# Three condition vectors moved from VectorE columns to TensorE row products

## The chip, the cores and the metric

The kernel runs on all 8 cores of one Trainium2 chip, one program on every core, without exchange between the cores. Each core computes 32 of the 256 output tokens. The metric is the device time of the slowest core in microseconds (us).

## The reference, cut to what matters

A two-layer decoder trunk. Sixteen condition vectors are computed from one input vector and used as shift, scale and gate of the norms and residuals:

```python
cond = (silu(c) @ w_cond + b_cond).reshape(B, 16, 1024)      # w_cond: 1024 x 16384, f32
# layer 0: norm, shift/scale, S5 mixer, gate; norm, shift/scale, PEER experts, gate
# shared K/V from the stream after layer 0
# layer 1:
h = modulate(rmsnorm(x, norm_mix[1]), m[0], m[1])
x = x + m[2] * window_attention(h, k, v, w_q, sinks, w_o)
h = modulate(rmsnorm(x, norm_ffn[1]), m[3], m[4])
x = x + m[5] * peer(h)                                       # vector 11
out = modulate(rmsnorm(x, final_norm), cond[14], cond[15])   # vectors 14 and 15

def peer(h):   # per token and head: top 16 of 128 x 128 experts
    ids, gates = route(h)
    act = gelu(einsum(h, u_tab[ids])) * gates
    return einsum(act, v_tab[ids])
```

The weights of the condition alone are 64 MB. Each core reads all of them.

## The kernel before, in words

**Token groups.** A core needs 160 tokens of layer 0 (its own 32 and the 128 before them, which its attention window sees), in five groups of 32 tokens, and then its own 32 tokens in layer 1 as a sixth group (`SEEN = 5`). For each group VectorE finds the experts (`route`), GpSimd gathers their rows of the u table and then of the v table (32 gathers of 128 rows of 1024 numbers each, 512 KB per gather), VectorE multiplies the u rows with the tokens (`dots`, 32 instructions), ScalarE applies gelu, VectorE spreads the weights (`weigh`), and TensorE sums the weighted v rows (`expert_sum`; "V sum" here). The gathers land in 13 slots of 512 KB in the tile `big` and go round: a slot is gathered into again once its row was used.

**Condition columns.** The 16 vectors are 128 columns of 128 numbers in the tile `cond`. Sixteen columns (two vectors) come at the start from TensorE: a block of 128 rows of `w_cond` is multiplied with a narrow padded `silu(c)` (`c_pad`), and eight blocks add up to one vector as a row, which is then turned into columns (`first_block`, `first_vector`). The other 112 come from VectorE: a load of 512 KB brings 128 rows of the transposed weights, and one instruction multiplies them with `silu(c)` in every partition and adds up along the row (L899, `cond_column`). 43 of these stand early; 69 are late columns: 25 in the phases of layer 0 (`PHASE_COLS`) and 44 after. Before, those 44 stand in VectorE's program thus: 6 ahead of the copy `half_out(4)`, which reads the last V sum of layer 0; 6 after the norm of the shared K/V, ahead of `keys_turned`; 8 and 5 after the softmax; 4 and 1 around the second norm and peer_q1; 4 within the dots of the sixth group; 10 behind its weighing, during its V sum.

**Order and queues.** The order on each engine is written out by hand, and each engine works its own program in order. SyncE (SP) issues all plain loads from one program, in order, with a wait ahead of each load whose slot must be free: the columns go round seven slots (`load_column`, L533, waiting for the column that used the slot), the rows of w_kv and of the first half of w_o go into eight chain slots (`load_chain`), and the second half of w_o and all of peer_q1 (the twelve late rows, L547) go into gather slots as the last V sum of layer 0 frees them. Before, SyncE's order there is: rows of w_kv, four columns, four rows of w_o, twelve columns, twelve late rows, 32 columns, of which the last eight go into chain slots. GpSimd issues the gathers (L618) from a queue of its own. In the queue tables q0 holds GpSimd's gathers and q1 the loads of SyncE.

**Layer 1 on the own tokens.** After the last V sum of layer 0 (L1648): copy of the sum by ScalarE and VectorE (L806, L1232), turn (L1665), residual, norm, shared K/V for the last 32 tokens (L1704, L1708), its copy (L817), turned keys (`keys_turned`, L1272 to L1276; L1716), scores (L1786), softmax, attention (L1793 to L1802), w_o (L1734, `own_parts`), residual, norm, peer_q1 (L1734), its turn (L1665) and copy (L1416), expert scores (L1610), `route`, `dots` (L1214), `weigh` (L1222, L1224), V sum, final norm and output.

## Time and profile before

| | |
|---|---|
| time, median of 3 runs | 1072.99 us (1070.25 to 1075.24) |
| the profiled execution's own time | 1072.59 us |
| its span on the slowest core (core 7) | 1070.8 us |
| spans of the cores 4, 5, 6 | 1059.3, 1069.2, 1065.1 us |
| spans of the cores 0 to 3 | 984.3 to 1015.6 us |
| TensorE matmuls, busy | 571.1 us, 53% |
| VectorE, busy | 632.5 us, 59% |
| ScalarE, busy | 140.5 us, 13% |
| GpSimd, busy | 491.8 us, 46% |
| DMA | 304.91 MB, 285 GB/s over the span |

The span runs from the first to the last instruction of the slowest core; the device time has a little around it. The first cores have fewer tokens before them, and gather less. Times within the profile are counted from the span's start. A busy share is a mean over stages with different limits. The stages from about 800 us on are those of the change: the last V sum of layer 0 until 876 us, the serial work of layer 1 from there to the route of its experts at 935 us, the gathers and dots until 1004 us, the last V sum until 1061 us.

### The profile page before, as it was taken

To read this page: it belongs to the slowest core of one execution; us is meant where nothing else is said; L and a number is where in the kernel's file an instruction comes from. 1 tells how busy PE (TensorE), PEld (TensorE's weight loads), DVE (VectorE), ACT (ScalarE), POOL (GpSimd) and SP (SyncE) were. 2 spreads that over 40 slices of the span, in tenths; PEclk is the share of its full clock that TensorE was granted. 3 is DMA by queue.
4 is the path that set the end of the run, shared out by engine and by line. 5 is a ranking of instruction groups with operands and counts; after the bars stand their busy time and mean duration, and the time that the engine had idled before them with its cause. 6 is when DMAs were issued, how large, how long until landed. Compare 5 with 4: busy or idle time off the path is not lost.

```text
span 1070.8 us, 10615 instructions; the slowest of 8 cores (984.3 to 1070.8 us)
## 1 busy us (share of the span) xinstructions
PE 571.1 (53%) x3784; PEld 281.2 (26%) x3784; DVE 632.5 (59%) x1404; ACT 140.5 (13%) x275; POOL 491.8 (46%) x401
## 2 busy tenths in 40 slices
PE   3579886779103960378029610864045855600387
PEld 1358776677101220112013100211011113300112
DVE  5796576373878237851758277911793018688901
ACT  3863101021101000110001000000000002210000
POOL 2010000000687577665877567852677200058870
PEclk9779757778556985699559965898569995855698
DMA  8644027999999999999999999999989976889894
GB/s 272 217 141 150 29 99 237 339 318 302 328 327 323 317 333 314 333 320 331 337 334 320 330 325 329 310 333 323 330 288 313 327 290 204 293 289 333 269 299 181
DMA packets 85012, 304.91 MB, mean 285 GB/s; under 512 B 10592, under 2 KB 11232, under 8 KB 84576
## 3 DMA queue, kind: packets, MB, share of 16 engines
q0 software_dynamic: 55296, 200.30, 57.1%
q1 hardware_dynamic: 28368, 102.17, 28.2%
q10 hardware_dynamic: 1296, 1.77, 0.6%
q8 instruction: 30, 0.49, 0.2%
q14 instruction: 22, 0.18, 0.0%
HBM read 305.12 MB, written 0.13 MB: 285 GB/s over the span
## 4 chain that ended last, share of the span: by engine, by line
DMA 39%; PE 25%; issue 16%; DVE 11%; POOL 6%; ACT 2%; ACTq 0%; POOLq 0%; DVEq 0%
DMA big<-u_tab,big 19%; DMA big<-v_tab,big 16%; PE upper L1648 7%; POOL big L618 6%; PE lower L1450 5%; PE lower L1523 3%; PE inner L1535 2%; DMA ring<-w_glu 2%; DMA ring<-w_out 1%; PE upper L1568 1%; DVE pT_before L1214 1%; PE upper L1563 1%; DVE big L1214 1%; PE inner L1665 1%; PE inner L1610 1%
## 5 line engine op out<-in xcount | busy, mean ns | idle before, releaser
L1648 PE MATMUL upper<-big 128*32 128x512 f32 x768 | 292.2, 636 | 338.7 <-DVE big L1224 274.9
L618 POOL DMA_INDIRECT big<-u_tab,big x192 | 244.1, 1271 | 419.8 <-DVE big L1194 210.2
L618 POOL DMA_INDIRECT big<-v_tab,big x192 | 234.0, 1219 | 84.2 <-issue 41.8
L1648 PEld LDWEIGHTS upper<-big 128*32 128x32 f32 x768 | 66.5, 114 | 556.0 <-DVE big L1224 276.9
L1214 DVE SCALAR_TENSOR_TENSOR big<-big 128x1024 bf16<-128x1024 f32 x96 | 117.5, 1224 | 150.9 <-DMA big<-u_tab,big 149.8
L1214 DVE SCALAR_TENSOR_TENSOR pT_before<-big 128x1024 bf16<-128x1024 f32 x96 | 117.4, 1223 | 34.5 <-DMA big<-u_tab,big 33.6
L1450 PE MATMUL lower<-big,ring 128*128 128x160 f32 x384 | 71.4, 354 | 23.1 <-DMA ring<-w_glu 11.7
L1450 PEld LDWEIGHTS lower<-big,ring 128*128 128x128 f32 x384 | 66.4, 231 | 28.8 <-issue 21.6
L1232 DVE COPY big<-upper 128x512 f32<-128x512 f32 x2 | 1.4, 692 | 102.8 <-PE upper L1648 102.8
L899 DVE SCALAR_TENSOR_TENSOR big<-big,c_row 128x1024 f32<-128x1024 f32 x38 | 45.3, 1220 | 13.6 <-DMA big<-w_cond 13.5
L899 DVE SCALAR_TENSOR_TENSOR cond_late<-cond_late,c_row 128x1024 f32<-128x1024 f32 x34 | 40.1, 1220 | 4.0 <-DMA cond_late<-w_cond 3.9
L806 ACT COPY big<-upper 128x512 f32<-128x512 f32 x10 | 5.5, 588 | 275.9 <-PE upper L1648 275.9
L899 DVE SCALAR_TENSOR_TENSOR cring<-cring,c_row 128x1024 f32<-128x1024 f32 x30 | 35.6, 1222 | 3.6 <-DMA cring<-w_cond 3.6
L1523 PE MATMUL lower<-big,ring 128*128 128x256 f32 x128 | 33.0, 423 | 4.3 <-DVE big L1071 4.3
L798 ACT ACTIVATE act_gelu<-big 128x32 f32<-128x32 f32 x6 | 1.4, 229 | 242.4 <-DVE pT_before L1214 242.4
L1523 PEld LDWEIGHTS lower<-big,ring 128*128 128x128 f32 x128 | 27.0, 214 | 9.0 <-issue 4.4
L1535 PE MATMUL inner<-big 32*128 32x64 f32 x512 | 23.9, 347 | 2.3 <-issue 2.3
L1632 PE MATMUL inner<-ident,big 128*128 128x128 f32 x96 | 14.4, 312 | 16.9 <-ACT big L780 16.9
L1535 PEld LDWEIGHTS inner<-big 32*128 32x128 f32 x512 | 22.3, 256 | 3.6 <-issue 3.2
L1472 PE MATMUL inner<-big,c_pad 128*32 128x512 f32 x64 | 15.2, 819 | 14.3 <-DMA big<-w_cond 14.3
L1665 PE MATMUL inner<-big 128*128 128x32 f32 x128 | 15.8, 277 | 8.4 <-ACT big L806 4.7
L1665 PEld LDWEIGHTS inner<-big 128*128 128x128 f32 x128 | 14.9, 191 | 15.6 <-ACT big L806 8.3
(292 smaller groups left out, 683.9 us busy)
## 6 DMA issues: line engine op xcount, KB each, us to landing
big<-w_cond SPq DMA_DIRECT2D x54, 512.0 KB, 11.5
cond_late<-w_cond SPq DMA_DIRECT2D x34, 512.0 KB, 11.2
cring<-w_cond SPq DMA_DIRECT2D x30, 512.0 KB, 10.5
ring<-w_in SPq DMA_DIRECT2D x8, 512.0 KB, 6.6
ring<-w_glu SPq DMA_DIRECT2D x8, 512.0 KB, 6.8
ring<-w_out SPq DMA_DIRECT2D x8, 512.0 KB, 14.1
ring<-peer_wq SPq DMA_DIRECT2D x8, 512.0 KB, 9.3
big<-peer_wq SPq DMA_DIRECT2D x8, 512.0 KB, 8.9
```

The lines of the kernel that those rows point to most:

```text
L618: nc.gpsimd.indirect_dma_start(gathered[:, n % GATHERS], None, (U_TAB if table == "u" else V_TAB)[g // SEEN], bass.IndirectOffsetOnAxis(id ...
L899: v.scalar_tensor_tensor(blk, blk, 1.0, c_row[:], ALU.mult, ALU.mult, accum_out=cond[:, col:col + 1])\
L1214: v.scalar_tensor_tensor(dump[count % 2], gathered[:, k], 1.0, h_tok[:, g % 2], ALU.mult, ALU.mult, accum_out=act_sum[:, g % 2, s:s + 1]). ...
L1450: last = mm(bank[m % 2][:, 0:KEYS_N], ring[:, (AT[name] + m) % 4, kc], src[:, kc], start=kc == 0, stop=kc == KC - 1)
L1472: last = mm(bank[4 + n][at:at + 32, :], c_pad[:, kc], cond0[i % len(cond0)][:, half * 512:half * 512 + 512], start=kc < 2, stop=kc >= KC - 2)
L1523: last = mm(bank[m % 2][:, 0:T], ring[:, m % 4, kc], h0[:, kc], start=kc == 0, stop=kc == KC - 1)
L1535: last = mm(bank[2 + q][:, c * STEPS_N:c * STEPS_N + STEPS_N], into_state[rows, i, ch, c], uT[rows, ch, i], start=i == 0, stop=i == STEP - 1)
L1563: mm(out[32 * q:32 * q + 32, cols], c_wide[:, s + 1, c, 4 * ch + q], seen_state[ch % 2][:, c, q], start=c == 0, stop=False)
L1568: last = mm(out[rows, cols], direct[rows, ch, s - i], uT[rows, ch, i, FIRST_OUT:STEPS_N], start=False, stop=i == s)
L1632: last = mm(bank[TOK_BANKS[ch // 4]][:, (ch % 4) * P:(ch % 4) * P + P], sq_part[:, ch], ident[:], start=True, stop=True)
L1648: done = mm(bank[SUM_BANKS[half]][part, :], spread[:, g % 2, s], gathered[:, k, half * 512:half * 512 + 512], start=s < QUAD, stop=s >= EX ...
L1665: last = mm(dst[:, ch * OWN:ch * OWN + OWN], src[:, ch * P:ch * P + P], select, start=True, stop=True)
```

## The change

The last three condition vectors (11, 14 and 15; 24 columns) are no longer VectorE columns. Their weights are loaded as 24 row blocks of 512 KB (`w_cond0` grows from 16 to 40 blocks, `w_cond` shrinks by 24), and TensorE multiplies each block with `c_pad`, two products of 512 columns per block (`last_blocks`): five between the attention's scores and its softmax result, one and two around the second norm, sixteen after the expert scores of the sixth group. ScalarE copies each finished row out of PSUM (`last_row_out`), TensorE turns it (`last_vector`), and VectorE adds the bias to all three once.

The other 20 of the 44 columns all stand ahead of `half_out(4)`, which reads the last V sum of layer 0. Bias and scale for the second norm follow them there.

SyncE's order changes with this: after the four rows of w_o come 20 columns, then the first seven row blocks (into the seven column slots as they come free), then the twelve late rows, then 17 row blocks, of which eight go into chain slots after w_kv and w_o were used, and nine into column slots after earlier blocks were multiplied.

`c_pad` gets memory of its own, the two small tiles of the norm move into `own_mask`, and w_o's products go to other PSUM banks (6 and 7 instead of 4 and 5).

```diff
+        def last_place(n):
+            if n < COND_SLOTS:
+                return late_place(COLUMNS_N + n)
+            if n < COND_SLOTS + CHAIN_SLOTS:
+                k = n - COND_SLOTS
+                return chain_slot[k], s_chain[k], 16 * 3
+            return late_place(COLUMNS_N + n - CHAIN_SLOTS)
...
+            def load_last(n):
+                slot, arrived, _ = last_place(n)
+                j = n - COND_SLOTS
+                if j < 0:
+                    sp.wait_ge(s_cdone, COLUMNS_N + j + 1 + FIRST_COLS - PE_COLS)
+                elif j < CHAIN_SLOTS:
+                    sp.wait_ge(s_used, CHAIN_AT["w_kv"] + j + 1 if j < 4 else CHAIN_AT["w_o"] + j - 4 + 1)
+                else:
+                    sp.wait_ge(s_lpe, j - CHAIN_SLOTS + 1 if j < CHAIN_SLOTS + COND_SLOTS else n - COND_SLOTS + 1)
+                sp.dma_start(slot, w_cond0[PE_COLS + n]).then_inc(arrived, 16)
...
             load_rows("w_o", range(4))
-            load_columns(12)
+            load_columns(COLUMNS_N - column)
+            for n in range(COND_SLOTS):
+                load_last(n)
             for i in range(len(LATE_ROWS)):
                 load_late(i)
-            load_columns(32)
+            for n in range(COND_SLOTS, LAST_ROWS):
+                load_last(n)
...
+            def last_row_out(n):
+                act.wait_ge(s_lpe, KC * n + KC)
+                nc.scalar.copy(last_rows[:, n], bank[LAST_BANK[n]][:, :]).then_inc(s_lrow, 1)
...
             part_norm(3, OWN)
+            last_row_out(0)
             act.wait_ge(*done("peer_q1"))
...
             exp_gates(SEEN)
+            last_row_out(1)
+            last_row_out(2)
             gelu_experts(SEEN)
...
             late_columns(PHASE_COLS[SEEN - 1])
-            late_columns(3)
-            late_columns(3)
+            late_columns(COLUMNS_N - column)
+            cond_bias(4)
+            scales(FFN1)
+            st.sync()
             half_out(SEEN - 1, SUM_BANKS, *summed(SEEN - 1))
...
-            late_columns(6)
             keys_turned(1, OWN, (s_kvown, 1), KT_BANK)
...
-            late_columns(5)
-            late_columns(3)
-            cond_bias(4)
-            scales(FFN1)
-            st.sync()
-            late_columns(5)
-            half_out(SEEN, TOK_BANKS, *done("w_o"))
+            half_out(SEEN, SUM_BANKS, *done("w_o"))
...
-            late_columns(4)
...
-            late_columns(1)
             route(SEEN)
-            dots(SEEN, lambda s: late_columns(s % 4 // 3 if s >= 16 else 0))
+            dots(SEEN)
             weigh(SEEN)
-            for a in range(0, EXPERT_SLOTS, 8):
-                late_columns((2, 3, 3, 2)[a // 8])
-            cond_bias(5)
+            dve.wait_ge(s_lvec, 3)
+            do(v.tensor_tensor(cond[:, P - LAST_ROWS:P], bank[TURN_BANK][:, 256:256 + LAST_ROWS], bcond[:, P - LAST_ROWS:P],
+                               ALU.add))
             scales(FINAL)
...
+            def last_blocks(count):
+                nonlocal last_n
+                for _ in range(count):
+                    slot, arrived, uses = last_place(last_n)
+                    pe.wait_ge(arrived, uses)
+                    kc = last_n % KC
+                    for half in range(2):
+                        at = 32 * (kc % 2 + 2 * half)
+                        done = mm(bank[LAST_BANK[last_n // KC]][at:at + 32, :], c_pad[:, kc], slot[:, half * 512:half * 512 + 512],
+                                  start=kc < 2, stop=kc >= KC - 2)
+                    done.then_inc(s_lpe, 1)
+                    last_n += 1
+
+            def last_vector(n):
+                pe.wait_ge(s_lrow, n + 1)
+                for c in range(4):
+                    done = mm(bank[TURN_BANK][:, 256 + n * KC + c:256 + n * KC + c + 5:4], last_rows[:, n, c * P:c * P + P],
+                              halves[:], start=True, stop=True)
+                done.then_inc(s_lvec, 1)
...
+            last_blocks(5)
             pe.wait_ge(s_pn, 1)
...
-            own_parts("w_o", h_own, TOK_BANKS)
+            own_parts("w_o", h_own, SUM_BANKS)
             turn_sum(SEEN)
+            last_blocks(1)
             part_squares(3, OWN)
+            last_blocks(2)
             pe.wait_ge(s_hf, 1)
...
+            pe.wait_ge(s_lrow, 1)
             scores(SEEN)
+            last_blocks(LAST_ROWS - KC)
+            for n in range(3):
+                last_vector(n)
             expert_sum(SEEN)
```

## Rows read from the trace of the kernel before

**Rows 1.** The page, part 4: the chain that ended last, by engine.

```profile
DMA 39%; PE 25%; issue 16%; DVE 11%; POOL 6%; ACT 2%; ACTq 0%; POOLq 0%; DVEq 0%
```

**Rows 2.** Windows: length; busy PE, PEld, DVE, ACT, POOL; PE clock, DMA share, GB/s.

```profile
805.00:830.00 25.00, 13.19 (x32) 2.39 (x27) 7.41 (x14) 0.00 (x0) 18.57 (x17) 1.00 0.98 319
...
960.00:985.00 25.00, 0.00 (x0) 0.00 (x0) 19.16 (x33) 0.00 (x0) 20.93 (x16) 0.50 0.99 328
985.00:1000.00 15.00, 0.00 (x0) 0.00 (x0) 14.58 (x26) 0.00 (x0) 13.11 (x8) 0.50 0.91 302
1000.00:1020.00 20.00, 12.34 (x32) 3.27 (x32) 16.78 (x30) 0.23 (x1) 17.08 (x11) 0.76 0.81 257
1020.00:1057.00 37.00, 33.06 (x87) 7.64 (x86) 0.00 (x0) 0.00 (x0) 20.79 (x21) 1.00 0.97 325
```

**Rows 3.** DMA queues (packets, MB, share): first 810 to 830, then 805 to 873.

```profile
q0 software_dynamic: 897, 3.15, 53.3%
q1 hardware_dynamic: 880, 3.21, 45.3%
...
q0 software_dynamic: 3662, 12.90, 59.3%
q1 hardware_dynamic: 2660, 9.73, 39.1%
```

**Rows 4.** Chain of waits: start, length, piece; a late V row.

```profile
845.12 28.61 DMA big<-v_tab,big
```

**Rows 5.** Timeline of TensorE in the V sum: start, length, instruction [idle before].

```profile
800.75 6.02 PE L1648 MATMUL upper<-big 128*32 128x512 f32 x24 [4.06 <-DVE big L1224]
...
830.24 1.90 PE L1648 MATMUL upper<-big 128*32 128x512 f32 x4 [1.76 <-DMA big<-v_tab,big]
```

**Rows 6.** Timeline of SyncE's issues, 801 to 853.

```profile
801.86 2.62 SPq L533 DMA_DIRECT2D cring<-w_cond  x3
...
846.75 4.69 SPq L547 DMA_DIRECT2D big<-w_o  x4
```

**Rows 7.** Timeline of VectorE at the end of that V sum.

```profile
875.72 0.69 DVE L1232 COPY big<-upper 128x512 f32<-128x512 f32 x1 [59.75 <-PE upper L1648]
```

**Rows 8.** Timelines of ScalarE and VectorE ahead of the turned keys.

```profile
888.65 0.36 ACT L817 COPY vN<-lower 32x256 f32<-32x256 f32 x1 [1.14 <-PE lower L1708]
...
890.00 0.41 DVE L1272 TENSOR_TENSOR big<-lower,big 32x256 f32<-32x256 f32 x1
```

**Rows 9.** Timeline of VectorE: copies of w_o's sum and of peer_q1.

```profile
915.86 0.69 DVE L1232 COPY big<-inner 128x512 f32<-128x512 f32 x1
...
932.29 0.42 DVE L1416 COPY big<-inner 128x256 f32<-128x256 f32 x1 [4.44 <-PE inner L1665]
```

**Rows 10.** Windows of TensorE: length, busy, clock, DMA share, GB/s; attention, then w_o.

```profile
900.00:910.00 10.00, 8.49 (x40) 0.50 0.69 228
910.50:913.90 3.40, 3.40 (x20) 0.50 0.99 296
914.00:915.75 1.75, 1.75 (x20) 1.00 1.03 421
```

**Rows 11.** Timeline of TensorE: pauses before softmax result, peer_q1 and last V sum.

```profile
900.29 0.48 PE L1793 MATMUL lower<-ident,probs 128*128 128x128 f32 x1 [5.19 <-DVE probs L1400]
...
923.33 5.72 PE L1734 MATMUL lower<-big 128*32 128x512 f32 x32 [2.15 <-DVE big L1263]
...
1006.27 9.20 PE L1648 MATMUL upper<-big 128*32 128x512 f32 x24 [70.42 <-DVE big L1224]
```

**Rows 12.** Lines by form, GpSimd: first 985 to 1018.5, then 1018.5 to 1047.

```profile
L618 POOL DMA_INDIRECT big<-v_tab,big x10 | 17.7, 1768 | 2.7 <-issue 2.7
...
L618 POOL DMA_INDIRECT big<-v_tab,big x23 | 23.8, 1035 | 6.2 <-issue 5.4 <-PE upper L1648 0.8
```

**Rows 13.** Timeline of VectorE between the last dot and the weighing.

```profile
1003.63 1.21 DVE L899 SCALAR_TENSOR_TENSOR cring<-cring,c_row 128x1024 f32<-128x1024 f32 x1
...
1004.77 0.18 DVE L1222 TENSOR_TENSOR act_gelu<-act_gelu,big 128x32 f32<-128x32 f32 x1
```

More of the change, by code:

```diff
@@ L107 @@
 PHASE_COLS = (0, 5, 8, 8, 4)
+LAST_ROWS = 3 * KC
+LAST_BANK = (4, 0, 1)
 COND_AT = {}
@@ L158, in build @@
         halves = sb("halves", [P, 2])
+        c_pad = sb("c_pad", [P, KC, 32])
         big = sb("big", [P, 32768])
@@ L253, in build @@
         q_tok = area(0, D)
+        last_rows = area(1024, 3, 512)
         s5_mem = ExitStack()
@@ L264, in build @@
         decay = sb("decay", [P, 2, 4, STEPS_N], c=s5_mem)
-        c_pad = sb("c_pad", [P, KC, 32], c=s5_mem)
         norm0 = sb("norm0", [P, 2, T], c=s5_mem)
@@ L305, in build @@
         dump = [pT[0].rearrange("p a b -> p (a b)").bitcast(BF16), pT[1].rearrange("p a b -> p (a b)").bitcast(BF16)]
-        std_part = sb("std_part", [P, P])
-        rstd_part = sb("rstd_part", [P, P])
+        std_part, rstd_part = own_mask[:, 0:P], own_mask[:, P:2 * P]
         rowm, nrowm, rsum, esink = (area(32008 + 4 * k, 4) for k in range(4))
@@ L423, in build @@
         s_final = sem("s_final")
+        s_lpe = sem("s_lpe")
+        s_lrow = sem("s_lrow")
+        s_lvec = sem("s_lvec")
         s_out = sem("s_out")
@@ L463, in build @@
         KV_BANK, KT_BANK, SCORE_BANK, TURN_BANK, TOK_BANKS, SUM_BANKS = 0, 1, 2, 3, (4, 5), (6, 7)
+        COLUMNS_N = P - FIRST_COLS - LAST_ROWS
         def late_place(i):
-            j = i - (P - FIRST_COLS - CHAIN_SLOTS)
-            if j >= 0:
-                return chain_slot[j], s_chain[j], 16 * 3
             k = (i - EARLY_COLS) % COND_SLOTS
             return cond_slot[k], s_cond[k], 16 * ((i - EARLY_COLS) // COND_SLOTS + 1)
+        def last_place(n):
[5 more added lines that the diff above has]
+            return late_place(COLUMNS_N + n - CHAIN_SLOTS)
         block = ctx.enter_context(nc.Block())
@@ L527, in load_column @@
                 slot, arrived, _ = late_place(i)
-                if i >= P - FIRST_COLS - CHAIN_SLOTS:
-                    j = i - (P - FIRST_COLS - CHAIN_SLOTS)
-                    sp.wait_ge(s_used, CHAIN_AT["w_kv"] + j + 1 if j < 4 else CHAIN_AT["w_o"] + j - 4 + 1)
-                elif i - EARLY_COLS >= COND_SLOTS:
+                if i - EARLY_COLS >= COND_SLOTS:
                     sp.wait_ge(s_cdone, i - COND_SLOTS + 1 + FIRST_COLS - PE_COLS)
                 sp.dma_start(slot, w_cond[i]).then_inc(arrived, 16)
+            def load_last(n):
[8 more added lines that the diff above has]
+                sp.dma_start(slot, w_cond0[PE_COLS + n]).then_inc(arrived, 16)
             def load_chain(name, m):
@@ L875, in _ @@
             nc.scalar.copy(h_own[:], bank[2][:, 0:KC * OWN].rearrange("p (a t) -> p a t", a=KC)).then_inc(s_oev, 1)
-            tokens_out(SEEN, TOK_BANKS, *done("w_o"))
+            tokens_out(SEEN, SUM_BANKS, *done("w_o"))
             part_norm(3, OWN)
+            last_row_out(0)
             act.wait_ge(*done("peer_q1"))
@@ L1736, in own_parts @@
                     last.then_inc(s_used, 1)
+            last_n = 0
+            def last_blocks(count):
[16 more added lines that the diff above has]
+                done.then_inc(s_lvec, 1)
             pe.wait_ge(s_hfull, KC)
@@ L1896, in lay_out @@
         "time_d": np.ascontiguousarray(np.broadcast_to(np.arange(STEPS_N, dtype=f), (P, STEPS_N))),
-        "w_cond0": np.ascontiguousarray(w_cond.reshape(KC, P, 16, D)[:, :, 0:2].transpose(2, 0, 1, 3)).reshape(16, P, D),
-        "w_cond": np.ascontiguousarray(cond_rows[FIRST_COLS:]),
+        "w_cond0": np.ascontiguousarray(w_cond.reshape(KC, P, 16, D)[:, :, [0, 1, 11, 14, 15]].transpose(2, 0, 1, 3)).reshape(40, P, D),
+        "w_cond": np.ascontiguousarray(cond_rows[FIRST_COLS:P - LAST_ROWS]),
         "w_in": blocks(s5_w_in[0]), "w_glu": blocks(s5_w_glu[0]), "w_out": blocks(s5_w_out[0]),
```

## The prediction

> **What bounds the kernel now.** The page comes first: on the chain that ended last, DMA holds 39% and TensorE 25% [rows 1], and its DMA pieces are gathers of expert rows. The change works from the expert sum of layer 0's last token group to the end, so the windows view is cut there. From 805 to 830 us the DMA engines are 98% busy at 319 GB/s; in layer 1's gathers they run at 328 GB/s (960 to 985), fall to 302 and 257 while VectorE multiplies columns, and return to 325 [rows 2]. Whoever moves a load in these stretches has to ask whom it pushes aside. The queue view answers: with column loads and gathers side by side (810 to 830) the gather queue q0 moved 3.15 MB and SyncE's q1 3.21 MB, half each; from 805 to the last V row q0 moved 12.90 MB and q1 9.73 MB, 0.333 MB/us together [rows 3]. In the chain of waits the last V rows stand as DMA: the one issued at 845.12 landed 28.61 us later, at 873.7 [rows 4]. Last comes the timeline of SyncE, VectorE and TensorE, for what is hidden.
>
> The profiled execution took 1072.59 us (span 1070.8, 1.8 around it), 0.4 us below the median of 1072.99. The sum starts from 1072.6.
>
> **Loads ahead of the last V sum.** Before, SyncE issues nine column loads from 801.86 on, is then silent, and from 846.75 loads the four late rows of w_o and eight of peer_q1 as V rows are consumed [rows 6]. After, it issues 17 columns and the first seven row blocks (24 loads of 512 KB, 0.524 MB each: 12.6 MB) and goes straight on to the twelve late rows (6.3 MB). Seven slots are outstanding throughout, and VectorE, idle here for 59.75 us before its copy [rows 7], frees one at once. So q1 has work until the last V row, and q0 keeps half. Its 12.90 MB need 12.90/0.1575 = 81.9 us at the half rate of 810 to 830, against 68 us: +13.9. At half of the mean rate, 0.1667, they need 77.4: +9.4. I take the middle, rounded up: **+12**. Upper end: TensorE takes four instructions to a row, six rows at 800.75 and the thirteenth at 830.24 [rows 5]; the other 19 at 3.33 us each (0.524/0.1575) end at 893, against 873.7: +19. The lower end of the whole term is 0, if gathers had slack; the 98% busy share speaks against that.
>
> VectorE's 14 more columns here (20 after the four of the phase, instead of six) are 14 x 1.14 = 16 us (start to start, [rows 13]) inside the 59.75 us of waiting: nothing. At half the rate one lands per 3.33 us, the last of 17 after 57 us, near 860. Bias and scale of layer 1's second norm move along, under 1 us in the same cover. About 6 MB of q1's 18.9 MB is left when the V sum ends; at 0.333 that is 18 us, and w_o reaches its first late row where its second half starts, near 914 [rows 10], 38 us after the sum. Half of that cover is unused.
>
> **The serial stretch of layer 1.** VectorE loses 24 columns. Six stand ahead of the turned keys: these start at 890.00, though their last input, ScalarE's copy, was ready at 888.65 + 0.36 = 889.01 [rows 8]: **-1.0**. Thirteen end just as w_o does (the copy of its sum starts at 915.86, with no wait listed), and behind the next four VectorE waits 4.44 us for TensorE [rows 9]; one stands in the wait for the scores. These give nothing by themselves.
>
> TensorE gains 24 blocks of two products. The nearest rows are the w_o and peer_q1 products of the same shape, 128x32 by 512 columns, four TensorE instructions to a row: 20 in 3.40 us at a granted clock of 0.50 (1.2 GHz), 20 in 1.75 us at 1.00 (2.4 GHz) [rows 10], so 0.68 or 0.35 us per block. Five stand before the softmax's end, where TensorE waits 5.19 us [rows 11]: 3.4 us, hidden with 1.8 us to spare. One and two stand around the norm, the two in the 2.15 us before peer_q1, the one in a like wait before it: 1.4 and 0.7 us. Sixteen follow the last scores: 11 us at the lower clock, and two of them wait for loads that reuse their slots; the next TensorE work starts 70.42 us after the scores. Behind the waits: nothing is queued on TensorE but those 16 and three vector turns; ScalarE's first row copy stands before the q copies, which wait for all of peer_q1 anyway, its other two beside the dots; VectorE's wait for the vectors falls behind its weighing, long after them. SyncE's last 17 loads wait for w_kv, w_o and block slots in order, and only the two last can meet a gather.
>
> The blocks may also hold up the clock. peer_q1 took 5.72 us, mostly at 0.50; 32 instructions at 0.0875 us are 2.8. I take **-2** (ends 0 and -2.9), since three blocks now fill the pause that precedes it. From 900 to 910 the attention's transposes and products keep TensorE busy for 8.49 us; half is 4.2, and w_o's first half another 1.65: up to -5.9. I take 0: those 8.49 of 10 us passed at 0.50 throughout [rows 10], and after the five blocks TensorE pauses again.
>
> The Trainium skill (TensorE: Matmul & The Clock Gate, section "What's actually happening") says that the clock is throttled by default and that activity releases it. The row of 900 to 910 shows a busy engine without release; by the rule taken plainly the five blocks earn the 5.9 us, and the sum would be 1070.2; rival (a) holds this case.
>
> **The end.** VectorE's dots of the last group lose four columns, its V sum ten. With columns packed between, a gather's descriptors took GpSimd 1.77 us; without VectorE beside it 1.035 [rows 12]. Against 328 GB/s the stretches 985 to 1000 and 1000 to 1020 miss 15 x 26 + 20 x 71 GB/s = 1.81 MB [rows 2], which is **-5.5** us for a stage that ends with its gathers. Lower end: only the column between the last dot and the weighing, -1.1 (1003.63 to 1004.77) [rows 13]. Upper end -7, both together and a little.
>
> Against this stands a sentence of the Trainium skill (SBUF — State Buffer, section "SBUF: two separate sides"): a VectorE instruction with two SBUF inputs blocks GpSimd only where the GpSimd instruction reads SBUF. No row here tells whether making descriptors does, and 1.77 against 1.035 us says that they are delayed. If it doesn't, VectorE's columns delay nothing, and rival (d) is the outcome.
>
> **Sum.** +12 - 1 - 2 - 5.5 = +3.5: 1076.1 us, **1076**.
>
> **Rivals.**
> (a) The repayment wins, faster: q0 loses only 9.4, the clock stays up from the five blocks on (-5.9 - 2.9), the end gives 7: 1072.6 + 9.4 - 1 - 8.8 - 7 = 1065.2. For it: the clock stands at 0.50 until 913.9 and at 1.00 from 914 on, after w_o's first products of that shape [rows 10]. Against it: the 1.8 us pause after the blocks.
> (b) Slower, by the V rows' pace: with both queues loaded to the end each row takes 3.33 us, q0 ends 19 us late, and no clock is gained: 1072.6 + 19 - 1 - 5.5 = 1085.1. It decides from the point where SyncE has no silence left between columns and late rows. For it: the chain waits for V rows already [rows 4]. Against it: 0.333 MB/us is the mean.
> (c) The loads cost the V sum nothing, because SyncE is held back by its slots or late rows: 1072.6 - 8.5 = 1064.1. Against it: seven free slots kept half of the rate in 810 to 830 [rows 3].
> (d) GpSimd isn't freed by the columns' removal: the end gives only 1.1, and 1072.6 + 12 - 3 - 1.1 = 1080.5. The 1.77 us speak against it.
>
> **Numbers.** Forecast 0.40 (own range 1070 to 1082), (a) 0.22, (b) 0.22, (c) 0.10, (d) 0.06. A measurement of this kernel tells about 0.5% from no change: 1067.6 to 1078.4. Faster: most of (c), some 0.6 of (a), a little of the forecast: 0.24. Slower: nearly all of (b) and (d), 0.3 of the forecast: 0.38. The rest is 0.38. The range reaches 2 to 3 us past (a) and (b), 1063 to 1088, and leaves out just under 0.2: the outer parts of (a), (b) and (c).
>
> **What would show it.** Right: q1 near 0.16 MB/us without a gap from 805 to the end of the V sum, VectorE's copy after that sum 9 to 14 us later; turned keys 1 us earlier against it; peer_q1 near 4 us; GpSimd's gathers near 1.3 us around the last weighing, and the stretch from last scores to last V row 5 us shorter. Wrong: a V sum ending within 5 us of 875.7, attention products at clock 1.00, or gathers still near 1.8 us without columns.

## The result, and the profile after

The changed kernel took 1088.60 us (median of 4 runs, 1081.59 to 1092.46) against 1074.06 for the kernel before, in runs of both on one chip (4 runs, 1070.25 to 1075.24). The ratio on record is 1.0105, with a 95% interval of 1.0066 to 1.0145: about 1.05%, or 11.3 us, slower (the two medians alone lie 14.5 us apart). The forecast was 1076; on the scale of 1074.06 the ratio means 1085.3, above the forecast's own 1070 to 1082, inside the whole range of 1063 to 1088 and within 0.2 us of rival (b). The median of 1088.60 by itself lies just past the range's end. The profiled execution took 1088.67 us (span 1086.8).

The slowest core is now core 6, before it was core 7, and single cores scatter by 2 to 5 us in each stretch. So the comparison goes by five stages read from VectorE's timelines, each a mean over cores 4 to 7 (those that end last in every profile). The marks are: the start of the weighing product of layer 0's last group (the instruction that writes `big` from `big` and `act_gelu`, 128x1024), the copies out of that V sum, of w_o's sum and of peer_q1, the weighing of the last group, and the copy of the last V sum. The table holds all profiles, those of the experiments below too, in us:

```
                        V sum   keys, attention,   to copy of   route, dots   last    sum
                        layer 0 w_o                peer_q1                    V sum
before                  75.98   40.62              16.90        74.21         54.20   261.9
after                   92.58   37.61              15.92        74.62         51.48   272.2
a2_after_again          93.76   38.25              15.97        74.77         52.66   275.4
e1_rows_only            76.88   39.51              16.34        75.08         52.24   260.1
e2_columns_only         92.12   40.48              17.31        74.40         53.54   277.9
e7_no_loads             78.96   37.12              15.38        74.95         52.27   258.7
e10_quiet_sum           60.06   43.62              15.16        75.00         52.15   246.0
e3_blocks_late          94.85   40.56              14.79        74.26         51.80   276.3
e4_idle_columns         94.64   37.21              15.55        76.03         51.70   275.1
e13_quiet_sum_ordered   62.33   39.13              15.29        75.15         51.68   243.6
```

After minus before: +16.6, -3.0, -1.0, +0.4, -2.7 = +10.3, near the 11.3 us of the ratio. The loss is in one stage, the V sum of layer 0, and the rest pays back 6.3 us, over a third of it.

From the page of the kernel after: the chain that ended last, by engine (before: [rows 1]).

```profile
DMA 33%; PE 29%; issue 19%; DVE 9%; POOL 6%; ACT 2%; ACTq 0%; SPq 0%; POOLq 0%; DVEq 0%
```

The chain's shares mislead here: DMA's share fell from 39% to 33% and TensorE's rose from 25% to 29%, although the time was lost to DMA. Which engine the chain is credited with, where gathers and products alternate, doesn't tell what a stage waits for. Cut to this stage alone the chain does: the V gathers hold 81% of 800 to 876 before and 80% of 800 to 900 after. The queue view says what delays them. Queues of the kernel after from 808 to 893 us, inside the V sum (packets, MB, share of 16 engines):

```profile
q1 hardware_dynamic: 4097, 14.95, 50.1%
q0 software_dynamic: 3680, 12.96, 49.0%
```

Beside it the windows of that stretch (columns as in [rows 2]) and the chain's late V rows:

```profile
808.00:833.00 25.00, 15.97 (x34) 2.97 (x30) 12.20 (x21) 0.00 (x0) 20.04 (x16) 0.90 0.99 327
833.00:858.00 25.00, 15.84 (x31) 2.99 (x32) 9.16 (x16) 0.00 (x0) 10.00 (x8) 0.93 0.99 323
858.00:893.00 35.00, 23.81 (x45) 4.22 (x44) 4.05 (x8) 0.00 (x0) 0.00 (x0) 0.90 1.00 334
...
823.70 29.55 DMA big<-v_tab,big
...
856.83 37.90 DMA big<-v_tab,big
```

The gather queue q0 moved the same 12.96 MB as before (12.90 in [rows 3]), the total rate is the same too (327, 323, 334 GB/s), and the DMA engines are 99 to 100% busy. What changed is q1: 14.95 MB instead of 9.73. In the last 35 us GpSimd issues nothing more, all gathers are queued, and a V row lands 37.90 us after its issue (before 28.61, [rows 4]). The timeline of SyncE's issues in the kernel after shows why (start, length, instruction; before: [rows 6]):

```profile
836.71 6.47 SPq L543 DMA_DIRECT2D cring<-w_cond  x3
846.09 10.30 SPq L555 DMA_DIRECT2D cond_late<-w_cond  x4
859.98 7.85 SPq L555 DMA_DIRECT2D cring<-w_cond  x3
867.87 2.97 SPq L569 DMA_DIRECT2D big<-w_o  x4
872.65 21.37 SPq L569 DMA_DIRECT2D big<-peer_wq  x8
```

Before, SyncE fell silent after nine column loads and came back at 846.75 with w_o. After, columns (L543), row blocks (L555) and late rows (L569) follow each other until the sum ends.

What was gained stands in the timelines of VectorE, ScalarE and TensorE (start, length, engine, line, operation, [idle before]); first the two copies of the sums and the turned keys between them, with ScalarE's copy that feeds these:

```profile
802.85 1.23 DVE L1257 TENSOR_TENSOR big<-big,act_gelu 128x1024 f32<-128x1024 f32 x1
...
896.77 0.69 DVE L1265 COPY big<-upper 128x512 f32<-128x512 f32 x1 [28.89 <-PE upper L1671]
...
910.46 0.36 ACT L842 COPY vN<-lower 32x256 f32<-32x256 f32 x1 [2.00 <-PE lower L1731]
...
910.91 0.41 DVE L1305 TENSOR_TENSOR big<-lower,big 32x256 f32<-32x256 f32 x1 [6.87 <-ACT vN L842]
...
934.58 0.69 DVE L1265 COPY big<-upper 128x512 f32<-128x512 f32 x1 [13.42 <-PE upper L1757]
```

The keys start 0.09 us after their input is ready (910.46 + 0.36 = 910.82), instead of 0.99 ([rows 8]). VectorE still waits 28.89 us for the V sum behind its 14 additional columns. TensorE in the stretch after them, as timeline and as windows (length, busy of the five engines, clock, DMA share, GB/s):

```profile
915.95 3.44 PE L1772 MATMUL inner<-cond_late,c_pad 128*32 128x512 f32 x16
...
921.22 0.33 PE L1841 MATMUL lower<-ident,probs 128*128 128x128 f32 x1 [0.97 <-DVE probs L1434]
...
929.02 3.64 PE L1757 MATMUL upper<-chain_late,h_own 128*32 128x512 f32 x16 [0.46 <-ACT h_own L905]
...
941.98 4.09 PE L1757 MATMUL lower<-big 128*32 128x512 f32 x32 [0.28 <-DVE big L1296]
```

```profile
915.90:919.30 3.40, 3.40 (x20) 0.86 (x20) 1.81 (x5) 1.26 (x7) 0.00 (x0) 0.54 0.00 0
921.00:926.00 5.00, 3.64 (x28) 2.67 (x28) 0.16 (x1) 1.05 (x2) 0.00 (x0) 0.99 0.02 3
926.00:929.00 3.00, 2.56 (x14) 1.72 (x12) 0.00 (x0) 0.37 (x1) 0.00 (x0) 0.50 0.00 0
929.00:932.40 3.40, 3.38 (x16) 0.80 (x20) 0.00 (x0) 0.00 (x0) 0.00 (x0) 0.50 0.31 19
```

On this core (6) the row products (L1772) stand ahead of the softmax result and run at about half clock (0.54). The attention's transposes and the first of its products then run at 0.99 for 5 us; before, that work passed at 0.50 throughout ([rows 10]). From 926 on the clock is 0.50 again, and w_o's first half is as slow as it was. peer_q1 took 4.09 us, before 5.72 ([rows 11]). Core 6 is the best case for both: on cores 4, 5 and 7 the first 5 us from the transposes have a mean clock of 0.91, 0.73 and 0.90, and peer_q1 takes 5.48, 5.64 and 5.46 us.

### The profile page after: what moved, and what is told of

Its sections match the earlier page's. It is cut to its first block, busy times and chain, and to the rows that moved or that the text cites. A ratio compares the mean times of both kernels' runs of the same rounds, so it can differ in the third digit from the quotient of the medians.

```text
span 1086.8 us, 10810 instructions; the slowest of 8 cores (972.7 to 1086.8 us)
## 1 busy us (share of the span) xinstructions
PE 605.4 (56%) x3904; PEld 292.8 (27%) x3904; DVE 606.4 (56%) x1356; ACT 142.4 (13%) x278; POOL 482.6 (44%) x401
## 3 DMA queue, kind: packets, MB, share of 16 engines
q10 hardware_dynamic: 1296, 1.77, 0.6%
## 4 chain that ended last, share of the span: by engine, by line
DMA 33%; PE 29%; issue 19%; DVE 9%; POOL 6%; ACT 2%; ACTq 0%; SPq 0%; POOLq 0%; DVEq 0%
DMA big<-v_tab,big 17%; DMA big<-u_tab,big 12%; PE upper L1671 11%; POOL big L643 6%; PE lower L1473 4%; PE lower L1546 3%; PE inner L1558 2%; DMA ring<-w_glu 2%; DMA ring<-w_out 2%; PE inner L1633 1%; DVE pT_before L1247 1%; PE upper L1591 1%; PE upper L1586 1%; DVE big L1247 1%; PE inner L1655 1%
## 5 line engine op out<-in xcount | busy, mean ns | idle before, releaser
L1671 PE MATMUL upper<-big 128*32 128x512 f32 x768 | 304.6, 657 | 319.5 <-DVE big L1257 198.6
L643 POOL DMA_INDIRECT big<-u_tab,big x192 | 239.8, 1249 | 432.9 <-DVE big L1227 214.4
L643 POOL DMA_INDIRECT big<-v_tab,big x192 | 229.5, 1195 | 97.6 <-issue 49.9
L1247 DVE SCALAR_TENSOR_TENSOR pT_before<-big 128x1024 bf16<-128x1024 f32 x96 | 117.6, 1225 | 37.6 <-DMA big<-u_tab,big 34.1
L1473 PE MATMUL lower<-big,ring 128*128 128x160 f32 x384 | 75.0, 366 | 24.7 <-DMA ring<-w_glu 11.1
L1473 PEld LDWEIGHTS lower<-big,ring 128*128 128x128 f32 x384 | 70.5, 243 | 29.9 <-issue 23.6
L932 DVE SCALAR_TENSOR_TENSOR cond_late<-cond_late,c_row 128x1024 f32<-128x1024 f32 x24 | 28.7, 1222 | 22.1 <-DMA cond_late<-w_cond 22.1
L932 DVE SCALAR_TENSOR_TENSOR cring<-cring,c_row 128x1024 f32<-128x1024 f32 x24 | 28.6, 1222 | 18.8 <-DMA cring<-w_cond 18.8
L1546 PEld LDWEIGHTS lower<-big,ring 128*128 128x128 f32 x128 | 26.4, 209 | 8.6 <-issue 4.4
## 6 DMA issues: line engine op xcount, KB each, us to landing
cring<-w_cond SPq DMA_DIRECT2D x30, 512.0 KB, 12.9
```

The lines of the kernel that those rows point to most:

```text
L643: nc.gpsimd.indirect_dma_start(gathered[:, n % GATHERS], None, (U_TAB if table == "u" else V_TAB)[g // SEEN], bass.IndirectOffsetOnAxis(id ...
L932: v.scalar_tensor_tensor(blk, blk, 1.0, c_row[:], ALU.mult, ALU.mult, accum_out=cond[:, col:col + 1])\
L1247: v.scalar_tensor_tensor(dump[count % 2], gathered[:, k], 1.0, h_tok[:, g % 2], ALU.mult, ALU.mult, accum_out=act_sum[:, g % 2, s:s + 1]). ...
L1473: last = mm(bank[m % 2][:, 0:KEYS_N], ring[:, (AT[name] + m) % 4, kc], src[:, kc], start=kc == 0, stop=kc == KC - 1)
L1546: last = mm(bank[m % 2][:, 0:T], ring[:, m % 4, kc], h0[:, kc], start=kc == 0, stop=kc == KC - 1)
L1671: done = mm(bank[SUM_BANKS[half]][part, :], spread[:, g % 2, s], gathered[:, k, half * 512:half * 512 + 512], start=s < QUAD, stop=s >= EX ...
```

## The experiments

The theory, called S in what was expected, is that the whole loss is the sharing of the DMA engines between q1's loads and the V gathers. Its rivals are VectorE's or TensorE's work in the same place. Two others, K (the clock that the blocks hold up) and G (GpSimd freed at the end), are about what is paid back. Runs of the kernel before that stood beside the experiments had medians of 1074.06, 1079.05 and 1081.84 on the chips used, so times are compared by ratios, or by stages within a profile. e1, e2, e10 and e13 are timed in several runs; e7, a2, e3 and e4 are one profile and one time each.

**Rows alone (e1_rows_only).** The row products stay, and the 20 columns are multiplied at places like those of before; the loads of all row blocks come behind the late rows.

```
             load_rows("w_o", range(4))
-            load_columns(COLUMNS_N - column)        # all 20, then 7 row blocks
-            for n in range(COND_SLOTS): load_last(n)
+            load_columns(12)
             for i in range(len(LATE_ROWS)): load_late(i)
+            load_columns(1); 4 row blocks; the other columns; 20 row blocks
...
-            late_columns(COLUMNS_N - column)        # VectorE, ahead of the V sum's copy
+            late_columns(6)                         # 5 ahead of the keys, 9 behind softmax
...
-            last_blocks(5) ... last_blocks(1)
+            last_blocks(4) ... last_blocks(2)
```

> The row products of the changed kernel, but the other 20 columns go back: six ahead of the copy of layer 0's last V sum, five ahead of the turned keys, nine behind the softmax; SyncE again issues twelve columns ahead of the late rows, and all 24 row blocks after them. Blocks on TensorE: four before the softmax result, two and two around the norm, sixteen after the scores. Stage lengths are means over cores 4 to 7, from the weighing to the copy of the V sum: 76.0 us before, 92.6 after. Theory S (SyncE's loads take half of the DMA rate from the gathers for as long as its queue isn't empty): the stage returns to 76 (74 to 79), the rest keeps what the changed kernel gained (serial stretch to the copy of w_o's sum 37.6 instead of 40.6, last V sum 51.5 instead of 54.2), and the time is 1066 to 1070 us. Rival R (the row blocks themselves, by their TensorE work or their loads, cost the time): the stage stays over 85 and the time over 1080.

Measured: ratio 0.997 (0.9935 to 1.0006), the V sum's stage 76.88 us. VectorE on core 6 (the weighing, the copy), and the queues from 798 to 869:

```profile
793.39 1.23 DVE L1269 TENSOR_TENSOR big<-big,act_gelu 128x1024 f32<-128x1024 f32 x1
...
871.44 0.69 DVE L1277 COPY big<-upper 128x512 f32<-128x512 f32 x1 [62.07 <-PE upper L1685]
```

```profile
q0 software_dynamic: 3693, 13.01, 56.8%
q1 hardware_dynamic: 2731, 9.97, 39.7%
```

q1's volume is back at that of before, and so is the stage. The row products as such cost nothing here; the loss came with where the loads stand. The stages behind kept less of the repayment than I had expected: keys to w_o 39.51 us instead of 37.6, the last V sum 52.24 instead of 51.5.

**Columns alone (e2_columns_only).** The kernel before, with 20 columns loaded and multiplied ahead of the V sum's copy instead of 12 loaded and six multiplied; no row products.

```
-            load_columns(12)
+            load_columns(20)
...
-            late_columns(3)
-            late_columns(3)
+            late_columns(20)
+            cond_bias(4); scales(FFN1); st.sync()   # and none at the keys, five behind softmax
```

> The kernel before with one part of the change alone: 20 columns instead of twelve are loaded ahead of the late rows, and VectorE multiplies all 20 ahead of the copy of the V sum; the other 24 remain VectorE columns at their later places. Eight more loads than before stand ahead of the late rows, seven fewer than in the changed kernel. Theory S: what counts is that SyncE's queue never falls silent, so the stage is as long as in the changed kernel, 89 to 94 us instead of 76, and the time 1085 to 1091. Rival A (the stage grows by the bytes added ahead of the late rows): 8 x 0.524 MB at 0.333 MB/us are 12.6 us, but then the changed kernel's 15 loads should have cost 23.6 and not 16.6; scaled to those 16.6, eight loads cost 8.9: 85 us, time 1080. Rival R (the rows cost it): stage 76, time 1073.

Measured: ratio 1.0137 (1.0058 to 1.0216), the stage 92.12 us. Queues from 811 to 895 on core 5:

```profile
q0 software_dynamic: 3800, 13.40, 50.7%
q1 hardware_dynamic: 3760, 13.71, 46.2%
```

This kernel issues eight loads more than before ahead of the late rows, the changed kernel 15, and the two stages are equal within the scatter. With eight more, q1 is already busy nearly to the end of the sum; further loads only stand longer in the queue. The columns' place makes the loss without any row product, and it brings none of the repayment: 40.48 and 17.31 us in the next two stages.

**The same VectorE work without the loads (e7_no_loads).** The changed kernel, where 14 of the 20 columns are multiplied but not loaded.

```
-            load_columns(COLUMNS_N - column)
+            load_columns(6)
...
-                dve.wait_ge(arrived, count)
+                if i < 74: dve.wait_ge(arrived, count)
+                else: ...                           # wait for the column before it in the slot
```

> The changed kernel without the loads of 14 of the 20 columns: VectorE multiplies them all the same, from what lies in the slots (so the values of two condition vectors are not computed). SyncE's ten loads that remain ahead of the late rows (three columns, seven row blocks) are about as many as the nine of before. Theory S: the stage from weighing to copy falls from 92.6 to 75 to 79 us, though VectorE and TensorE do all of the changed kernel's work. Rival D (VectorE's 14 columns in that stage cost it, by holding up the copy or GpSimd's gathers): it stays above 85. Time under S 1064 to 1071.

Measured: 1071.24 us, the kernel before beside it 1079.05; the stage took 78.96 us. Queues from 808 to 877 on core 5:

```profile
q0 software_dynamic: 3733, 13.17, 57.7%
q1 hardware_dynamic: 2762, 10.08, 40.6%
```

VectorE's 20 columns all stand ahead of the copy here, and 13.6 of the 16.6 us are gone. It is the loads, not the multiplications. Of the 3 us that stay, about one goes with q1's volume, which is a little above that of before (10.08 against 9.73 MB); the rest is within what the stage scatters between cores.

**The opposite: fewer loads beside the sum than before (e10_quiet_sum).** If S is right, the kernel before lost time here as well. As e1, with three columns ahead of the late rows instead of 12.

```
-            load_columns(12)
+            load_columns(3)
             for i in range(len(LATE_ROWS)): load_late(i)
-            load_columns(1)
+            load_columns(7)
...
-            late_columns(6)
+            late_columns(3)                         # 5 ahead of the keys, 12 behind softmax
```

> Theory S carried on: like the kernel with rows only, but SyncE issues just the first three columns of that stretch ahead of the late rows (ten columns are multiplied ahead of the copy up to that point minus three), and the other 17 columns come after them: five ahead of the turned keys, twelve behind the softmax. Beside the V sum q1 then moves three columns and the late rows instead of nine columns and the late rows, six loads or 3.1 MB less. Theory S: at 0.333 MB/us the stage falls by some 9 us, from 76 to 66 or 70; behind it VectorE's twelve columns behind the softmax (13.7 us) end 1 to 3 us after w_o. Time 1058 to 1064. Rival B (a V sum without column loads meets another limit, GpSimd's issue or the slots): stage 73 to 77, and with the columns' delay the time is 1066 to 1072. Rival C (the 17 columns' loads come too late for the serial stretch): that stretch grows by over 8 us and takes the gain back.

Measured: ratio 0.9858 (0.9778 to 0.9939), the stage 60.06 us, shorter than the 66 to 70 expected. I had counted six loads fewer beside the sum; on core 6 q1 moves nothing from 799 to 838, so all nine column loads of before are gone from it. The queues from 804 to 858 on core 6, and VectorE ahead of the keys on core 7:

```profile
q0 software_dynamic: 3651, 12.86, 75.6%
q1 hardware_dynamic: 1061, 3.90, 21.1%
```

```profile
863.38 1.23 DVE L944 SCALAR_TENSOR_TENSOR cring<-cring,c_row 128x1024 f32<-128x1024 f32 x1 [5.48 <-DMA cring<-w_cond]
...
870.90 0.41 DVE L1317 TENSOR_TENSOR big<-lower,big 32x256 f32<-32x256 f32 x1
```

The same 12.9 MB of gathers, with 3.90 MB beside them. Part of the gain is lost behind the sum: the columns ahead of the keys are loaded behind twelve late rows, VectorE waits 5.48 us for one of them, and keys to w_o take 43.62 us instead of 40.62.

**The changed kernel again (a2_after_again)**, as the neighbour of the next two.

> The changed kernel once more, as the measure for the next two on the same chip. Stage means over cores 4 to 7 as in its first profile: weighing to copy of the V sum 92.6 us, from there to the copy of w_o's sum 37.6, to the copy of peer_q1 15.9, to the last weighing 74.6, to the copy of the last V sum 51.5; each within 1.5 us.

Measured: 1090.61 us, the kernel before beside it 1081.84. Its stages repeat those of the first profile within 1.2 us each.

**The blocks away from the attention (e3_blocks_late).** Five row products no longer stand ahead of the softmax result, but behind the turn of w_o's sum.

```
-            last_blocks(5)
             pe.wait_ge(s_pn, 1)
...
-            last_blocks(1)
+            last_blocks(6)
```

> The changed kernel with the five blocks ahead of the softmax result moved behind the turn of w_o's sum, where now six stand; nothing else differs. Theory K (those five blocks hold the clock at 1.00 through the transposes and half of the attention's products): in this kernel the transposes and products run at 0.50, as in the kernel before, and the stretch from the copy of the V sum to the copy of w_o's sum is 1.5 to 2.5 us longer than the changed kernel's 37.6. Rival N (that stretch is shorter because VectorE's columns are gone from it): unchanged within 0.7 us. The six blocks take some 3 us of a 2 us pause behind it, so that the next stretch may grow by about 1 us.

Measured: 1090.06 us; keys to w_o 40.56 us against 37.61 and 38.25. TensorE on core 6, where the transposes start at 921.21 and w_o at 931.31 (columns as above):

```profile
921.00:926.00 5.00, 3.65 (x17) 2.51 (x18) 0.15 (x1) 1.05 (x2) 0.00 (x0) 0.50 0.00 0
926.00:931.00 5.00, 4.85 (x25) 3.37 (x24) 0.00 (x0) 0.12 (x1) 0.00 (x0) 0.50 0.01 3
...
931.31 3.64 PE L1757 MATMUL upper<-chain_late,h_own 128*32 128x512 f32 x16 [0.46 <-ACT h_own L905]
...
945.40 3.64 PE L1757 MATMUL lower<-big 128*32 128x512 f32 x32 [1.15 <-DVE big L1296]
```

Without the blocks the whole attention runs at 0.50 and takes 10.1 us from transposes to w_o, on all of the cores 4 to 7. With them it takes 7.8 on core 6 of the kernel after (921.22 to 929.02), and 7.6 to 9.2 over these cores of the two profiles of the changed kernel: 0.9 to 2.5 us less, 1.7 on average. In the stage, which holds w_o too, the difference is 2.3 to 3.0. So theory K holds for the attention. I had expected the next stage to be longer for six blocks in it; it was 1.1 us shorter (14.79). There the clock is at 1.00 through the whole of peer_q1, which takes 3.64 us on all four cores, in the two profiles of the changed kernel 4.09 to 5.64 and before 5.72 to 6.10. The blocks are worth something at either place. The two stages together are 1.1 to 1.8 us shorter with five of them ahead of the softmax result, by single profiles.

**Columns back at the end, without loads (e4_idle_columns).** The changed kernel with 14 instructions of a column's form and size on data that are there: four among the last dots (one of them between last dot and weighing), ten behind the weighing.

```
-            dots(SEEN)
+            dots(SEEN, lambda s: idle_column() if s >= 16 and s % 4 == 3 else None)
             weigh(SEEN)
+            for _ in range(10): idle_column()
```

> The changed kernel with 14 VectorE instructions of the columns' form put back at their old places, four in the last dots and ten behind the last weighing, on data that lie in memory already, without any load (their results are used by nothing). Theory G (these instructions hold up GpSimd's gathers, so that taking them away gave the last V sum its 2.7 us): GpSimd's gathers go back to 1.7 us and more behind the weighing, and the last V sum's stage grows from 51.5 to 53.5 to 55 us; the stage of the dots grows by 1 us at most, from the one instruction between the last dot and the weighing. Rival F (the 2.7 us come from elsewhere, as from the missing loads or the state of TensorE's clock): 51 to 52.5 us.

Measured: 1091.76 us. GpSimd's V gathers from 20 us ahead of the weighing to 15 behind it, on core 7 of e4 and then of a2 (busy, mean ns | idle before), and the windows from 5 us ahead to 15 behind, in the same order:

```profile
L643 POOL DMA_INDIRECT big<-v_tab,big x15 | 22.0, 1467 | 4.0 <-issue 4.0
```

```profile
L643 POOL DMA_INDIRECT big<-v_tab,big x19 | 22.1, 1163 | 5.1 <-issue 5.1
```

```profile
1020.32:1040.32 20.00, 13.60 (x39) 3.54 (x40) 17.74 (x32) 0.23 (x1) 16.82 (x12) 0.74 0.99 333
```

```profile
1018.49:1038.49 20.00, 13.32 (x35) 3.60 (x36) 5.38 (x10) 0.23 (x1) 15.95 (x16) 0.72 1.01 336
```

Beside VectorE's columns a gather takes GpSimd longer, 1.47 against 1.16 us (1.45 to 1.58 against 1.13 to 1.16 over cores 4 to 7). But on this core the DMA engines are as busy and as fast with them as without, so what GpSimd is late with seems to have been queued ahead; and the last V sum takes 51.70 us against 52.66 on average. On core 4 the engines do lose some (share 0.89 at 283 GB/s against 0.99 at 320), and even there the V sum takes 53.15 us against 53.48. Theory G falls, with a limit: in the kernel before a gather took 1.77 us ([rows 12]), more than here. The dots' stage is 1.26 us longer (76.03 against 74.77), about the one instruction ahead of the weighing.

**Both gains at once (e13_quiet_sum_ordered).** e10, with the seven columns that the keys and the softmax need issued behind the first four late rows instead of behind all twelve.

```
             load_columns(3)
-            for i in range(len(LATE_ROWS)): load_late(i)
+            for i in range(4): load_late(i)
             load_columns(7)
+            for i in range(4, len(LATE_ROWS)): load_late(i)
```

> The kernel with the quiet V sum, but SyncE issues the seven columns after the first four late rows instead of after all twelve: peer_q1's eight rows, needed 40 us later, now come behind them. In the kernel it stems from VectorE waited 5.5 us and more ahead of the turned keys for these columns, and the stretch from the V sum's copy to the copy of w_o's sum was 43.6 us. Theory S: from the moment SyncE starts on the late rows its queue isn't empty in either order, so the V sum's stage stays at 60 us (58 to 63), while the serial stretch falls to 38 to 40; ratio to the kernel before 0.979 to 0.984. Rival O (what matters for the V sum is which loads are in the queue: the seven columns need not wait for V rows, so they push more): the stage grows by 4 us or more and takes the gain back.

Measured: 1060.25 us (median of 6) against 1081.84, ratio 0.982 (0.9781 to 0.9859): faster than both kernels. SyncE on core 6, VectorE's weighing and copy there, and the queues from 804 to 867:

```profile
835.16 5.58 SPq L579 DMA_DIRECT2D big<-w_o  x4
840.78 1.87 SPq L548 DMA_DIRECT2D cring<-w_cond  x3
842.70 4.30 SPq L548 DMA_DIRECT2D cond_late<-w_cond  x4
847.04 19.25 SPq L579 DMA_DIRECT2D big<-peer_wq  x8
```

```profile
803.28 1.23 DVE L1271 TENSOR_TENSOR big<-big,act_gelu 128x1024 f32<-128x1024 f32 x1
...
867.19 0.69 DVE L1279 COPY big<-upper 128x512 f32<-128x512 f32 x1 [54.66 <-PE upper L1687]
```

```profile
q0 software_dynamic: 3964, 13.96, 70.6%
q1 hardware_dynamic: 1639, 6.00, 26.7%
```

SyncE issues nothing from the weighing to 835.16, and the stage takes 62.33 us. Keys to w_o take 39.13, so the wait of e10 is gone. The five stages sum to 243.6 us, 18.3 less than before; the ratio means 19.5.

## Why the prediction was right or wrong

The kernel became slower for the reason that carried most of the forecast's sum, but by 11 us and not by 3.5. Term by term, against the means of the two profiles of the changed kernel:

- **Loads ahead of the last V sum, +12: right mechanism, too small.** Measured +16.6 and +17.8. q1 had work without a gap, as said, and e1, e2, e7 and e10 show that the loads alone do it. The step that failed is that q0 keeps half until the last V row. Over the 85 us from 808 to 893 it moved 12.96/85 = 0.152 MB/us, less than both of the halves that I took (0.1575 and 0.1667). Queues of the kernel after, first 820 to 880, then 880 to 893:

```profile
q0 software_dynamic: 2773, 9.73, 51.4%
q1 hardware_dynamic: 2776, 10.11, 48.2%
...
q1 hardware_dynamic: 747, 2.73, 59.4%
q0 software_dynamic: 443, 1.60, 39.1%
```

In the middle the two queues moved equal numbers of packets, and q0's 9.73 MB in 60 us are 0.162 MB/us: the half that was forecast. In the last 13 us q0 fell to 0.123, and from 808 to 820 it had 0.136 (1.63 MB). Cores 4, 5 and 7 show the same: 0.160 to 0.163 in the middle, 0.10 to 0.14 in the last 13 us. At 0.162 throughout, 12.96 MB would take 80 us, 12 more than the 68 of before, which is the term as forecast; the two ends make the other 5. The kernel before had such an end too: from 860 to 873 its q0 moved 1.48 MB, 0.114 MB/us. A half rate taken flat left that out. Why q0 gets less than half at the ends no run here separates.

- **A simpler sum** fits all kernels: the stage takes what all queues move in it, at 0.31 to 0.34 MB/us. q1's 3.90, 6.00, 9.73, 9.97, 10.08, 13.71 and 14.95 MB (e10, e13, before, e1, e7, e2, after) go with 60.1, 62.3, 76.0, 76.9, 79.0, 92.1 and 92.6 us. From first to last that is 32.5 us for 11.05 MB, 2.9 us for each MB (2.7 where each core's whole stage is the window). It is a reading and not yet a forecast: what q1 moves before the stage ends has to be found first. Eight loads more (4.2 MB) ahead of the late rows added 4.0 MB and 16.1 us in e2, fifteen (7.9 MB) only 5.2 MB and 16.6 us in the changed kernel, as the rest fell behind the sum.
- **VectorE's 14 more columns, nothing: right** (e7; 28.89 us of waiting left).
- **Keys, -1.0: right** (0.99 to 0.09 us).
- **Attention's clock, 0: wrong.** I argued from the pause behind the five blocks, and from work that had kept TensorE busy at 0.50 for 10 us. The clock rose all the same, on core 6 for 5 us of lighter work; by e3 it is worth 0.9 to 2.5 us in the attention and 2.3 to 3.0 with w_o. Attention products at clock 1.00 were among the signs of being wrong that I had named. The full -5.9 was too much: the clock fell ahead of the last products and of w_o. The Trainium skill (TensorE: Matmul & The Clock Gate, section "What's actually happening") says that activity releases the throttle; the pair of after and e3 agrees with it where the row of the kernel before seemed not to. By that rule taken plainly the gain was 5.9, by the runs half of it.
- **peer_q1's clock, -2: right in sign, half in size.** The stage gained 1.0 and 0.9. 4.09 us on core 6 and 5.46 on core 7 show that the three blocks ahead of it don't always hold the clock up. The step that failed is that three fill the pause: with six and two there (e3) peer_q1 took 3.64 us on all four cores, and the stage was 2.1 us shorter than before.
- **The end, -5.5: most of it failed.** The kernels that have no columns there (after, a2, e1, e7, e10, e3, e13) need 126.1 to 127.4 us for the last two stages, 126.9 on average; before, e2 and e4 need 128.4, 127.9 and 127.7, or 128.0. So the columns cost about 1.1 us, the lower end of the term and rival (d)'s price. The failed step is the one from missing bytes to time. The stretch from 1000 to 1020 did miss bytes, 257 GB/s, but core 7 was the deepest of the cores (see the next rows), and a missing byte is only late if the stage waits for it at its end. e4 holds the columns' effect on GpSimd apart, and its V sum was no longer.

Windows of the kernel before around its last weighing on cores 5 and 6, the same distance from it as 1000 to 1020 on core 7:

```profile
1001.37:1021.37 20.00, 12.65 (x36) 3.05 (x36) 16.91 (x32) 0.23 (x1) 17.09 (x11) 0.73 0.84 284
```

```profile
996.37:1016.37 20.00, 12.37 (x37) 3.01 (x38) 17.03 (x32) 0.23 (x1) 16.93 (x11) 0.77 0.86 279
```

The Trainium skill (SBUF — State Buffer, section "SBUF: two separate sides") exempts VectorE's instructions with two SBUF inputs unless the GpSimd instruction reads SBUF. e4 against a2 shows that a gather takes GpSimd longer beside such instructions all the same, 1.47 against 1.16 us; whether by that lock no run here shows. The effect on the time is that of rival (d), for another reason than (d) gave.

Rival (b) met the time, 1085.1, and its deciding point, a SyncE without silence, is what happened. Its terms did not hold singly: it took +19 for the V sum (+16.6 and +17.8 measured), no clock, and -5.5 for the end, so that its time fits is in part luck: too much for the sum, nothing for the clock, too much back at the end. The forecast's misses were +4.6 to +5.8 in the V sum, +4.4 at the end, +1 at peer_q1 and about -2 in the attention.

Open: the single profiles of before and after differ by 2.7 us in the last V sum, where the means over all kernels give about 1; e4's gathers were not as slow as those of before, so a part of that difference may be GpSimd's after all. The dots' stage should have lost its 1.1 us and gained 0.4; the last two row blocks of the changed kernel are loaded there (1.05 MB), and no run separates them.

## What to carry to other kernels

A stage that waits for DMA with its engines 98% busy takes the bytes of all queues that move in it. So a load that is moved into it costs its bytes at the full rate, however idle the engine that uses it (2.9 us here for each MB that moves before the stage ends); and a share of the rate read in the middle of such a stage does not hold at its ends. Move loads out of such a stage, and issue first what the serial stretch behind it needs, as e13 does. An engine that looks delayed, GpSimd here, is worth its delay only if the stage is shown to wait for it at its end. Small products placed in a pause ahead of a serial chain can raise TensorE's clock for the work behind the pause; here that was worth 2 to 3 us, and whether it came differed between cores.

## What the runs showed of the hardware

Two queues that both had work moved equal numbers of packets: 2773 of q0 and 2776 of q1 from 820 to 880 us, with 51.4 and 48.2% of the engines' time, so that a gather's packet took about 7% more time than a plain load's. The Trainium skill (DMA: Bandwidth & Descriptors, section "Queues, rings and completion order") says that an engine goes round between the queue rows packet by packet; these counts agree with it, as far as the profile's packets (3.5 to 3.6 KB on average here) are those of the page. The nearly even time of the whole stretch, 49.0 and 50.1% from 808 to 893, comes from its ends, where q1 moves more packets (747 against 443 from 880 on).

The attention's first products ran at 0.99 on core 6 behind five row blocks, and at 0.50 on all of the cores 4 to 7 without them (e3). peer_q1 ran at 1.00 on all four cores behind eight row blocks (e3), and at 0.64 to 0.66 on average on three of the four behind three (the kernel after). So in both places the clock went with what TensorE had done ahead of the work.
